# One fused transformer-style layer: prompt columns of h shared by two engines, masks and v of the samples earlier, the last two down products done together

## The edit

There are three parts.

1. Start. The full values of columns 0 to 3 of the prompt are written by ScalarE, after it has written all the high halves, and those of columns 4 to 7 by VectorE. VectorE modulates the sample columns after its full values of the first group and no longer before them. TensorE begins the first product of a group column by column and not once all eight are there.
2. Samples. GpSimd makes the masks of the recurrence at the very start of the program. The transposed v is a step of its own ("v"), and the diagonal and level steps no longer wait for its load; all steps up to the readout stand earlier, and the readout is cut into one step for each head.
3. End. The down product of turn 9 is no longer put between the two up products of turn 10. After all up products, the parts of turn 9 and turn 10 are summed in PSUM: first turn 9 alone for three token tiles, then turn 10 for these, then both for the other six. The halves of turn 10 lie in other buffers, those of its weights in h, so GpSimd splits these weights once the last up product has been read. VectorE adds one sum per part, multiplies the tile by its gate, and adds the scaled tile to x, which GpSimd did before. ScalarE squares each half tile by itself.

The diff, cut to its core ("..." marks what is left out):

```diff
@@ -345,7 +345,7 @@
...
     def low_part(eng, g, k, name):
-        eng.wait_ge(sem("h_full"), g * KD + k + 1)
+        eng.wait_ge(sem("h_full_act" if k < KD // 2 else "h_full_dve"), g * KD // 2 + k % (KD // 2) + 1)
         if g == NG - 1:
@@ -425,6 +425,7 @@
...
         pool.wait_ge(sem("consts"), 2)
+        level_masks(pool)
         for s in range(2):
@@ -464,6 +465,13 @@
...
                 act.activation(h[:, 0, :, NP_:], M[:, :, NP_:], ACT.Copy).then_inc(sem("h_sample_hi"), 1)
+
+        for g in range(NG):
+            for k in range(KD // 2):
+                act.wait_ge(sem("h_hi"), g * KD + k + 1)
+                prompt = M[:, k, g * G:min((g + 1) * G, NP_)]
+                act.activation(prompt, prompt, ACT.Identity, scale=scale1[:, k, 0:1], bias=shift1[:, k, 0:1]) \
+                    .then_inc(sem("h_full_act"), 1)
 
@@ -559,17 +567,21 @@
...
         dve.wait_ge(sem("in_pT"), NT + SLOTS)
-        sample = M[:, :, NP_:].rearrange("p k (b l) -> p k b l", l=LS)
-        for n, (op, par) in enumerate(((ALU.mult, scale1), (ALU.add, shift1))):
-            dve.tensor_tensor(sample, sample, par[:, :, 1:C].unsqueeze(3).to_broadcast([P, KD, NB, LS]), op) \
-                .then_inc(sem("h_sample"), 1)
-            dve.wait_ge(sem("h_sample"), n + 1)
+        def modulated_samples():
+            sample = M[:, :, NP_:].rearrange("p k (b l) -> p k b l", l=LS)
+            for n, (op, par) in enumerate(((ALU.mult, scale1), (ALU.add, shift1))):
+                dve.tensor_tensor(sample, sample, par[:, :, 1:C].unsqueeze(3).to_broadcast([P, KD, NB, LS]), op) \
+                    .then_inc(sem("h_sample"), 1)
+                dve.wait_ge(sem("h_sample"), n + 1)
+
         for g in range(NG):
-            for k in range(KD):
+            for k in range(KD // 2, KD):
                 dve.wait_ge(sem("h_hi"), g * KD + k + 1)
...
                 dve.tensor_scalar(prompt, prompt, scale1[:, k, 0:1], shift1[:, k, 0:1],
-                                  ALU.mult, ALU.add).then_inc(sem("h_full"), 1)
+                                  ALU.mult, ALU.add).then_inc(sem("h_full_dve"), 1)
+            if g == 0:
+                modulated_samples()
             for k in range(KD // 2, KD):
@@ -655,13 +667,14 @@
...
                 for kt in range(KD):
+                    if s == 0 and j == 0:
+                        pe.wait_ge(sem("h_hi"), g * KD + kt + 1)
                     last = pe.matmul(ps[s][:, g, 0:G], ws.halves[:, s, a, kt * P:(kt + 1) * P],
...
             for g in range(NG):
-                pe.wait_ge(sem("h_hi"), (g + 1) * KD)
                 if g == NG - 1:
@@ -733,7 +746,7 @@
...
 def chunk_in(eng, x, u, s):
-    eng.wait_ge(sem(f"{x}in{s}"), u * 48 + 48)
+    eng.wait_ge(sem(f"{x}in{s}"), u * 32 + 32)
 
@@ -837,12 +850,14 @@
...
     T1 = levels + 1
-    if step == "in":
-        chunk_in(pe, x, u, s)
+    if step == "v":
+        pe.wait_ge(sem(x + "v_in"), 16)
         pe.wait_ge(sem(x + "kdt"), c + 1)
...
         last.then_inc(sem(x + "vT"), 1)
+    elif step == "diagonal":
+        chunk_in(pe, x, u, s)
         pe.wait_ge(sem(x + "lnms"), c + 1)
@@ -853,16 +868,17 @@
...
         last.then_inc(sem(x + "kdT"), 1)
-    elif step == "o":
-        pe.wait_ge(sem(x + "fin"), c * 2 + 3)
-        pe.wait_ge(sem(x + "taken"), c * T1 + (T1 + 1))
-        pe.wait_ge(sem(x + "state"), c * H + 1)
-        pe.wait_ge(sem(x + "on"), c + 1)
-        for hd in range(H):
-
-            pe.matmul(head(po, hd), head(vt, hd), head(A, hd), start=True, stop=x == "s_")
-            last = inter(hd)
-        last.then_inc(sem(x + "o"), 1)
+    elif str(step).startswith("o"):
+        hd = int(step[1:])
+        if hd == 0:
+            pe.wait_ge(sem(x + "fin"), c * 2 + 3)
+            pe.wait_ge(sem(x + "taken"), c * T1 + (T1 + 1))
+            pe.wait_ge(sem(x + "state"), c * H + 1)
+            pe.wait_ge(sem(x + "on"), c + 1)
+        pe.matmul(head(po, hd), head(vt, hd), head(A, hd), start=True, stop=x == "s_")
+        last = inter(hd)
+        if hd == H - 1:
+            last.then_inc(sem(x + "o"), 1)
     elif str(step).startswith("state"):
@@ -900,7 +916,7 @@
...
         sp.wait_ge(sem(written), 16 * H)
-        sp.dma_start(heads(dst[:, 0, :]), kfv_scratch[n, :, :, NP_:T]).then_inc(sem("s_in0"), 16)
+        sp.dma_start(heads(dst[:, 0, :]), kfv_scratch[n, :, :, NP_:T]).then_inc(sem("s_v_in" if n == 2 else "s_in0"), 16)
     for n in (2, 3):
@@ -913,14 +929,11 @@
...
 
-def g_gpsimd(pool):
+def level_masks(pool):
 
...
         pool.memset(ap, 1.0).then_inc(sem("mask"), 1)
-    pool.wait_ge(sem("ada_done"), SLICES + 2 * KD)
-    for ap in (Kl[:, :, :], A[:, :], S[:, :]):
-        pool.memset(ap, 0.0).then_inc(sem("mask"), 1)
-    pool.wait_ge(sem("mask"), 5)
+    pool.wait_ge(sem("mask"), 2)
 
@@ -1029,9 +1049,10 @@
...
 
-    steps = {3: last_ada_columns, 6: gate_rows, 8: "in", 9: 0, 11: 1, 12: 2, 14: 3, 16: "kd", 18: "o", 34: "ms"}
-    steps.update({20 + 3 * b // 2: f"state{b}" for b in range(NB)})
-    assert SLEVELS == 4 and len(steps) == 10 + NB
+    steps = {1: last_ada_columns, 3: gate_rows, 6: "diagonal", 7: 0, 8: "v", 9: 1, 11: 2, 13: 3, 15: "kd", 34: "ms"}
+    steps.update({17 + hd: f"o{hd}" for hd in range(H)})
+    steps.update({21 + 3 * b // 2: f"state{b}" for b in range(NB)})
+    assert SLEVELS == 4 and len(steps) == 10 + H + NB
 
@@ -1693,14 +1714,18 @@
...
     wup = WeightStream("wup", wup_raw, sb(ctx, "wup_halves", [P, 2, 2, KD * P], F32R))
-    X = sb(ctx, "x_tile_mid", [P, 2, D])
+    mid_only = ExitStack()
+    X = sb(mid_only, "x_tile_mid", [P, 2, D])
     ps = [pb(ctx, f"p_up{s}", [P, NG, 512]) for s in range(2)]
...
     xn = (Q[:, 1, 0:D], Q[:, 3, 0:D])
-    mid_stat = sb(ctx, "stat_mid", [P, 8])
+    mid_stat = sb(mid_only, "stat_mid", [P, 8])
+    mid_only.close()
+    ff_last = (sb(ctx, "mlp_hidden_last", [P, 2, T], F32R), h[:, :, 0, :])
+    wd_last = h[:, :, 1:3, 0:D]
     first_raw = [M[:, :, s * P:(s + 1) * P] for s in range(2)]
@@ -1742,7 +1767,10 @@
...
     def history_psum(n):
-        return ps[0][0:HISTORY[n][0].shape[1], n // 4, (n % 4) * P:(n % 4 + 1) * P]
+        return ps[n // 4][0:HISTORY[n][0].shape[1], 2, (n % 4) * P:(n % 4 + 1) * P]
+
+    last_sums = (pdn, ps[0][:, 0:2, :], ps[1][:, 0:2, :])
+    AHEAD = len(last_sums)
 
@@ -1879,12 +1907,12 @@
...
             up_tiles(KF - 2, 1)
-            down_tile(TURNS - 1)
-
-            for t in range(NT):
-                pool.wait_ge(sem(f"x1_in{t}"), 16)
-                pool.wait_ge(sem("out_scaled"), t + 1)
-                pool.tensor_tensor(Xo[t % len(Xo)], Xo[t % len(Xo)], out_tile(t), ALU.add).then_inc(sem("y"), 1)
+            pool.wait_ge(sem("wd_in"), TURNS * 16)
+            wup.arrived(pool, KF - 1, 1)
+            pool.tensor_tensor(wd_last[:, 0], wd_raw[:, :, :], ones[:, 0:1].unsqueeze(1).to_broadcast([P, 2, D]),
+                               ALU.mult).then_inc(sem("wd_hi"), 1)
+            pool.wait_ge(sem("wd_hi"), TURNS)
+            pool.tensor_tensor(wd_last[:, 1], wd_raw[:, :, :], f32(wd_last[:, 0]), ALU.subtract).then_inc(sem("wd_lo"), 1)
 
@@ -1933,9 +1961,10 @@
...
 
-            def hidden(g, f, following=True):
+            def hidden(g, f, last=False):
 
                 n = g * 2 + f
+                following = not last or f == 0
                 gate = ps[0]
@@ -1951,26 +1980,36 @@
...
                 act.wait_ge(sem("ff_full"), n + 1)
-                act.wait_ge(sem("down_mm"), g * DOWNS + 1)
-                act.activation(ff[:, 0, f, :], y[:, :], ACT.Copy).then_inc(sem("ff_hi"), 1)
+                if last:
+                    act.wait_ge(sem("x1_out0"), 16 * (NPT // 2 + 1) + 1)
+                    act.wait_ge(sem("x1_out1"), 16 * (NPT // 2) + 1)
+                    act.activation(ff_last[f][:, 0, :], y[:, :], ACT.Copy).then_inc(sem("ff_hi"), 1)
+                else:
+                    act.wait_ge(sem("down_mm"), g * DOWNS + 1)
+                    act.activation(ff[:, 0, f, :], y[:, :], ACT.Copy).then_inc(sem("ff_hi"), 1)
 
...
                 hidden(g, 1)
-            hidden(TURNS - 1, 0)
-            hidden(TURNS - 1, 1, False)
+            hidden(TURNS - 1, 0, True)
+            hidden(TURNS - 1, 1, True)
             act.preload_act_table_set("natural_log_exp_and_others")
-            act.wait_ge(sem("history_T"), 1)
-            for n, (src, _) in enumerate(HISTORY):
-                act.activation(rows[0:src.shape[1], n, :], history_psum(n), ACT.Copy).then_inc(sem("history_rows"), 1)
-
             link = Link(act, sem("out_norm"))
...
             for t in range(NT):
-                act.wait_ge(sem("down_free"), (TURNS - 1) * DOWNS + 2 * t + 2 + SLOTS)
-                link(act.activation(y[:, 0:D], out_tile(t), ACT.Square, accum_out=stat[:, t, 0:1]))
-                link(act.activation(stat[:, t, 1:2], stat[:, t, 0:1], ACT.Ln, scale=1.0 / D, bias=eps[:, :]))
```

(115 more changed lines are left out.)

## What the kernel has to compute

```python
def trunk(x, c, S_in, cb_in, fb_in, lbs, params):
    ada = silu(c) @ w_ada + b_ada
    sh1, sc1, gt1, sh2, sc2, gt2 = split(ada, 6)
    h = rmsnorm(x, g_pre_mix) * (1.0 + sc1) + sh1
    m, S, cb = token_mixer(h, S_in, cb_in, ...)   # HGRN2 recurrence (q, f, i, g) beside a short gated convolution (b, c, v)
    x = x + gt1 * rmsnorm(m, g_post_mix)
    h = rmsnorm(x, g_pre_ffn) * (1.0 + sc2) + sh2
    gate, val = split(h @ w_up, 2)
    gate, fb = causal_dwconv(gate, fb_in, ffn_conv_w)
    ff = (silu(gate) * val) @ w_down
    return x + gt2 * rmsnorm(ff, g_post_ffn), S, cb, fb
```

## The kernel as it stood

| what | value |
|---|---|
| time, median of 3 runs (lowest to highest) | 1819.03 us (1816.44 to 1819.42) |
| the profiled execution's own time, its span | 1816.54 us, 1814.8 us |
| mean granted TensorE clock | 0.984 |
| busy share: PE, PEld, DVE, ACT, POOL | 97%, 91%, 47%, 23%, 29% |
| down products of turn 9 (108 matmuls, undisturbed) | 24.68 us, from 1717.73 us |
| one VectorE addition of a down part (128 x 512) | 0.69 us |
| one VectorE scale-and-gate of a token tile, undisturbed; beside GpSimd | 1.28 us; 2.50 us |
| ScalarE's square, log and exponential of a token tile | 1.06, 0.29 and 0.20 us |
| store of the last token tile, from its issue at 1811.75 us to the end of the span | 3.05 us |
| granted clock in 1770 to 1780 us, in 1780 to 1800 us | 0.83, 1.00 |

### One profiled run, no edit

The page is one execution under the profiler, slowest core; times in us unless marked ns, Lnnn a source line. Parts: engine busy times, 40 slices in busy tenths (PEclk is TensorE's granted clock), DMA queues, the critical chain, the costliest instruction groups (busy, mean ns, idle before and its releaser), DMA issues.

```text
span 1814.8 us, 24860 instructions
## 1 busy us (share of the span) xinstructions
PE 1755.0 (97%) x9865; PEld 1649.2 (91%) x9865; DVE 847.8 (47%) x1030; ACT 416.0 (23%) x594; POOL 531.1 (29%) x256
## 2 busy tenths in 40 slices
PE   5899999999999999998999999999999999999996
PEld 2799999999999999997789999999999999999984
DVE  5620234767764102233344654554645545456456
ACT  4331411333333111002443211111011121110203
POOL 1522332111113233332452421323313222133224
PEclk8899999999999999999999999999999999999998
DMA  9364524122201112111323202111021010110204
GB/s 367 123 230 166 155 59 116 47 70 59 70 7 53 40 38 96 35 48 42 124 84 102 82 13 69 31 39 58 14 67 46 23 58 23 58 46 23 92 28 163
DMA packets 145610, 139.06 MB, mean 77 GB/s; under 512 B 4643, under 2 KB 130834, under 8 KB 142482
## 3 DMA queue, kind: packets, MB, share of 16 engines
q1 hardware_dynamic: 142530, 126.49, 21.8%
q10 hardware_dynamic: 3024, 11.80, 1.7%
HBM read 116.99 MB, written 19.19 MB: 75 GB/s over the span
## 4 chain that ended last, share of the span: by engine, by line
PE 50%; DVE 1%; issue 1%; ACT 0%; DMA 0%; POOLq 0%; POOL 0%; ACTq 0%
PE p_up L184 29%; PE p_down L2190 14%; PE p_m L2119 5%; PE p_up L2162 1%; PE p_m L2143 1%; DVE middle L2097 1%; PE p_x1T L2130 0%; DVE middle L2066 0%; DMA q<-w_o 0%; POOLq L1747 0%; DVE w_o_halves L1979 0%; POOL wup_halves L170 0%; ACT w_o_halves L1897 0%; DVE mlp_hidden L2060 0%; DVE gate_conv L2053 0%
## 5 line engine op out<-in xcount | busy, mean ns | idle before, releaser
L184 PE MATMUL p_up<-h,wup_halves 128*128 128x384 f32 x3024 | 526.4, 334 | 0.7 <-POOL wup_halves L170 0.7
L184 PEld LDWEIGHTS p_up<-h,wup_halves 128*128 128x128 f32 x3024 | 524.7, 188 | 1.8 <-POOL wup_halves L170 1.0
L2190 PE MATMUL p_down<-w_down_halves,mlp_hidden 128*128 128x512 f32 x1188 | 274.8, 392 | 6.4 <-DVE mlp_hidden L2060 3.4
L2190 PEld LDWEIGHTS p_down<-w_down_halves,mlp_hidden 128*128 128x128 f32 x1188 | 222.8, 189 | 55.8 <-DVE middle L2066 6.8
L184 PE MATMUL p_ring<-h,ws_halves 128*128 128x384 f32 x1152 | 229.0, 347 | 0.0
L170 POOL TENSOR_TENSOR wup_halves<-wup_raw,wup_halves 128x1024 fp32r<-128x1024 f32 x42 | 118.6, 2823 | 356.0 <-ACT wup_halves L165 356.0
L184 PEld LDWEIGHTS p_ring<-h,ws_halves 128*128 128x128 f32 x1152 | 199.6, 191 | 3.8 <-issue 3.8
L184 PE MATMUL p_levels_and_tokens<-h,ws_halves 128*128 128x384 f32 x1152 | 202.6, 334 | 0.0
L184 PEld LDWEIGHTS p_levels_and_tokens<-h,ws_halves 128*128 128x128 f32 x1152 | 200.0, 188 | 0.5 <-issue 0.5
L155 POOL TENSOR_TENSOR ws_halves<-ws_raw,ones 128x1024 fp32r<-128x1024 f32 (+1 forms) x48 | 78.1, 1628 | 378.9 <-PE p_levels_and_tokens L184 149.1
L2066 DVE TENSOR_TENSOR middle<-middle,p_down 128x512 f32<-128x512 f32 x180 | 123.1, 687 | 108.9 <-PE p_down L2190 106.1
(11 more groups left out here) (256 smaller groups left out, 1718.5 us busy)
## 6 DMA issues: line engine op xcount, KB each, us to landing
wup_raw<-w_up SPq DMA_DIRECT2D x42, 512.0 KB, 3.9
w_ada_slice<-w_ada SPq DMA_DIRECT2D x16, 1024.0 KB, 7.6
ws_raw<-w_in SPq DMA_DIRECT2D x28, 512.0 KB, 4.2
w_down_raw<-w_down SPq DMA_DIRECT2D x11, 1024.0 KB, 6.0
w_ada_first<-w_ada SPq DMA_DIRECT2D x8, 1024.0 KB, 16.9
ws_raw<-w_bgate SPq DMA_DIRECT2D x16, 512.0 KB, 3.9
k_logf_v_scratch<-middle ACTq DMA_DIRECT2D x12, 576.0 KB, 3.0
x_after_mixer_scratch<-x_tile_mid SPq DMA_DIRECT2D x9, 512.0 KB, 2.6
```

What stands on the lines that cost most here:

```text
L184: last = pe.matmul(out[:, 0:G], self.halves[:, s, a, kt * P:(kt + 1) * P], moving[:, b, kt, g * G:(g + 1) * G], start=(j == 0 and kt == 0) ...
L2190: last = pe.matmul(pdn[:, half, :], ff[:, a, f, t * P:(t + 1) * P], wd[:, b, f, half * HALF:(half + 1) * HALF], start=(j == 0 and f == 0), ...
```

## A guess before measuring

TensorE was taken to set the time nearly everywhere, plus whatever follows its last matmul. From 1819.0 us, end -13.8, samples -2.8 and start +1.0 gave 1803.4 us, expected between 1799 and 1809 us.

## Timing with the edit

Faster: a run takes 1.3% less time than it did.

| | before | after |
|---|---|---|
| time, median (lowest to highest) | 1817.74 us (1814.43 to 1819.42), 4 runs | 1794.78 us (1794.23 to 1797.17), 4 runs |
| ratio to before, 95% interval | | 0.9873 (0.9855 to 0.9891) |
| span of the profiled execution | 1814.8 us | 1792.5 us |
| mean granted clock | 0.984 | 0.992 |

The account below looks back on a forecast made before the run.

Parts of the forecast that it names:

- The end: From the last up product to the program's end: 13.8 us saved, as 3.4 + 6.4 + 5.3 - 1.3.
- the wait of 3.4 us for the last hidden tile: TensorE's wait after the last up product: claimed to go, covered by three tiles of turn 9 (8.2 us).
- all 6.4 us of their delay before: Last down products, 31.1 us against 24.7 unhindered: claimed 6.4 us of pairs of parts waiting for their bank would go.
- The split of the last weights in their new place: GpSimd splitting after the last up product: claimed about 1.3 us more than the 8.2 us of turn 9 tiles cover.
- The start: First products: TensorE starts 4 us earlier but then waits for low halves; 1 us lost in all.
- The low halves: Start: last low half claimed near 74.5 us, against 73.2 us at which the last 32 matmuls began before.
- The 62 us: Start: claimed time near which ScalarE's high halves are all done and GpSimd gets full columns.
- The samples: Samples' recurrence: starts some 5 us earlier, before GpSimd's splits slow it; the wait of 2.8 us goes.
- The rival that was named: Wait before last weights halves the clock for 180 matmuls: 41 us more, 1844 us; slower overall was given 0.02.

## Review

### Why the prediction was right in its direction and too small in its size

**What decided the time.** The kernel became 23.0 us faster, 1817.74 to 1794.78 us, where 15.6 us had been forecast (1819.0 to 1803.4 us), mainly by its end: with the end alone put back it took 1809.29 us, 14.5 us more. The samples' part is worth 3.2 us between the two traces and 7.8 us by the medians when it alone was put back, the start 3.3 us when it alone was put back. The parts sum to 25.6 us against 23.0, which their intervals (0.1 to 0.3% to each side, 2 to 5 us) allow.

**The end: right in its sum.** 13.8 us were forecast, and the traces give 13.6: 7.9 us on TensorE (59.8 to 51.9 us from the last up product to the last matmul, with the turn 9 down product counted in both) and 5.7 us behind the last matmul (12.3 to 6.6 us). The down product of turn 9 covered the wait of 3.4 us for the last hidden tile, and apart from the new wait named below the last down products ran without a gap. The prediction put all 6.4 us of their delay before down to parts that waited for their PSUM bank. The trace of before shows 4.4 us of that, five gaps of 0.6 us in which a group of twelve matmuls came every 3.62 and not every 2.74 us. The other 2.0 us are the first 48 matmuls behind the 3.4 us wait, 12.97 us at a granted clock of 0.87 where the same number takes 10.97 us undisturbed. This went too, since the clock is 1.00 behind the new wait. The split of the last weights in their new place cost a wait of 1.48 us where 1.3 was forecast. Of the 5.7 us behind the last matmul, GpSimd's addition of x is 2.5: with it alone put back, 9.1 us followed the last matmul, and the kernel took 1798.71 us. The rest, the queue of operations behind the last tile, was not tested by itself.

**The start: wrong in sign, and this is the step that failed.** The prediction had TensorE waiting longer for low halves and 1 us lost, because GpSimd "gets full columns only after all of ScalarE's high halves, near 62 us", so that the last 32 matmuls would begin about 1 us later and take as long as before. In the profiled pair the first products ended 5.4 us earlier: an error of 6.4 us. It has three parts.

- The clock, 2.8 us. The last 32 matmuls took 8.6 us before, at a granted clock of 0.64, and 5.8 us after, at 1.00, that is 2.4 GHz. TensorE had waited once for 3.2 us before, and waits twice, 1.7 and 2.2 us, after. The prediction did not look at the clock here.
- Chance, 2.4 us: the first high half of h began that much earlier in the profiled execution, as told below.
- The low halves, 1.2 us. GpSimd had to wait for ScalarE, but only until 57.3 us, which is 15.7 us after the first high half and not the 18.0 us that were counted. ScalarE's high halves of the last group wait for the sample columns. The two operations of VectorE on these took 2.8 and 3.3 us beside GpSimd's weight splits before; in their new place, behind these splits, they took 1.2 us each. (The 62 us come out with the old durations; the prediction does not say which it used.) The last low half was done at 70.5 and not at 74.5 us.

What gains in the start is the sharing of the columns, and mostly by the clock of the last 32 matmuls. From the first high half to the end of the first products it took 37.7 us before, 37.6 us with VectorE making all columns again, 36.4 us with the whole start put back, and 33.7 to 35.3 us in five profiled executions with the shared columns. Averages of 37.2 and 34.5 us make 2.8 us: some 0.8 us because the last 32 matmuls begin sooner, some 2.0 us because they run faster. By the times, the kernel took 1798.08 us with the whole start put back and 1799.77 us with the sharing alone undone, 3.3 and 5.0 us more than the kernel after.

The 2.4 us are chance. The last eight modulation matmuls, from which the scale is made, began at the same time in the two traces (37.69 and 37.76 us) but took 1.94 us at a granted clock of 0.50 in the kernel before and 1.06 us at 1.00 in the kernel after. So VectorE's small scale operation began 0.5 us into a GpSimd split or ended just as one began, and took 1.94 or 0.32 us. Executions with the same start code began their high halves anywhere from 41.2 to 44.8 us.

The Trainium skill, page "SBUF — State Buffer", section on who interferes with whom, says that a VectorE instruction with two SBUF inputs and a GpSimd instruction that reads SBUF shut each other out for a whole instruction. By that rule the trace agrees: the scale operation, begun at 42.05 us inside a split, ended at 43.99 us, 0.1 us after the split (41.55 + 2.34 = 43.89 us). The two sample operations of the kernel before agree as well: each ended 1.1 us after the split in which it had begun (46.83 against 45.75 us, 50.11 against 49.04 us), and one takes 1.2 us alone.

**The samples: nearly the right sum from the wrong parts.** The forecast was that a wait of 2.8 us goes, and the traces give 3.2 us. The wait did go: VectorE's two operations on the first level's decays (128x256) took 2.1 and 2.5 us beside GpSimd's splits of the weights before, and take 0.4 us each now that they start 4.8 us earlier against the g tiles. (Whether the masks, the loads or the order of the steps did it was not tested one by one.) But the collision only moved: the second of these operations two levels later now takes 2.5 us beside a split, and new waits of 1.0, 1.1 and 1.3 us came, the first of them behind it. They sum to 3.4 us, more than the wait that went. What paid for them is the granted clock, which the prediction did not look at here either. In the kernel before, TensorE was at 0.82 around the 2.8 us wait and at 0.58 for 8.1 us from the fourth readout head on, though busy throughout. The fourth readout head took 3.4 instead of 1.9 us there, and the next sixteen g matmuls 4.5 instead of 3.0 us. With eight g matmuls between the heads the clock was 1.00 over all four; only behind them it fell to 0.69 for 5.5 us. An estimate from the durations of the slowed groups of matmuls against the same groups elsewhere: the low clock cost some 5.0 us in this stage before and 1.7 us after. With the heads put together again, and nothing else undone, it was 0.56 over 10.4 us, and the kernel took 1799.13 us, 4.4 us more than the kernel after; its samples' stretch was 3.7 us longer. So this term was too small as well: with masks, loads and steps of the samples all put back the kernel took 1802.61 us, 7.8 us more, where 2.8 had been counted.

The Trainium skill, page "TensorE: Matmul & The Clock Gate", section on the HAM clock gate, says that the clock goes between 1.2 and 2.4 GHz by how busy TensorE has lately been. The waits of this case agree in part: 3.2 us of idling was followed by 0.64. The readout does not follow from the busy share in the records, in which the ends of matmuls are modelled: TensorE was busy for 10.35 of 10.35 us while the clock was 0.56. What in small matmuls the gate reacts to is open.

**The range.** 1799 to 1809 us was too narrow, and 1794.78 us lies 4.2 us below it. It left no room for the clock or for engines slowing each other, which moved the start's term by 6.4 us in the profiled pair (from 1.0 us lost to 5.4 us gained, 2.4 us of this by chance).

**The rival that was named**, a clock at half through all the last matmuls, did not come: the down matmuls after the 1.48 us wait follow each other at 0.23 us, at a granted clock of 1.00.

### What to carry to other kernels

When an operation moves, do not carry its duration along: ask which engine ran beside it in the old place and which will in the new one. Count what a wait costs with the matmuls behind it, since several short waits may leave the clock alone where one longer wait halves it. Small matmuls were better put between large ones than in one run here, and a comparison of two traces should be checked against others with the same code before a difference of 2 us in it is called an effect.

### What was not expected of the hardware

- In a run of small matmuls the granted clock fell without any idling in the records: four readout heads in a row (in the records each has 16 matmuls of 16 columns and two of 128) gave 0.56 for 10.4 us and 0.70 for 7.8 us after them; with eight matmuls of 384 columns between the heads it was 1.00 over 13.3 us. It fell in three of three executions with the heads in a row and in none of five with them apart.
- One wait of 2.9 to 4.3 us before the last 32 of the first products let these take 7.3, 8.6 and 8.6 us in three executions; after two waits of 0.7 to 2.2 us they took 5.8 us in four of five executions and 7.4 us in the fifth. The same waits are thus not always followed by the same clock.
- A wait of only 1.07 us behind the four separate heads was followed by a lower clock in four of five executions (eight g matmuls of 2.48 us in the kernel after, granted clock 0.69 over 5.5 us, and of 2.42, 2.42 and 2.19 us in three others). In the fifth, with the start put back, they took 1.69 us. So the heads apart make this loss smaller and do not remove it.
